# The last expert's step put in the order of the other experts, with its turn inside the down products of the expert ahead

## The diff under test

The last expert's step takes gate, up and down in the order of the loop, with the weights loaded in that order. The hidden activations are made by VectorE within the step. TensorE does three of the four slabs of the down product of the expert ahead, then turns the last expert's hidden activations, then does the fourth slab, and then the last expert's own down product. The parts of the turned activations go to `x_hi` and `x_lo`, because `h_hi` and `h_lo` are still read; the last product goes to `proj_ps`, because `pT_ps` holds the output of the expert ahead. ScalarE makes the high part after the first of the last four slabs, VectorE the low part after the second. The output of the expert ahead is copied out (`act_y`), for its scatter, after ScalarE's last slab. The core of the diff:

```diff
@@ sp: loads @@
-                        self.load(sp, "step", e1 - 1, i, order=(0, 2, 1))
+                        self.load(sp, "step", e1 - 1, i)
@@ TensorE @@
+            def pe_last_down(self, pe, e):
+
+                pe.wait_ge(self.h_lo, after(e))
+                pe.wait_ge(self.silued, after(e))
+                self.product(pe, "step", e + 1, 0, proj_ps, x_hi, x_lo)
...
-                    self.pe_gate(pe, "step", e1 - 1)
-                    self.pe_down(pe, e1 - 1, e1 - 2, NS)
-                    self.pe_up(pe, "step", e1 - 1, 2 * NS)
+                    self.pe_gate_up(pe, "step", e1 - 1)
+                    self.pe_down(pe, e1 - 1, e1 - 2, 2 * NS, range(NS - 1))
                     self.pe_turn_h(pe, e1 - 1, last_one=True)
-                    self.pe_down(pe, e1, e1 - 1, 0)
+                    self.pe_down(pe, e1 - 1, e1 - 2, 2 * NS, range(NS - 1, NS))
+                    self.pe_last_down(pe, e1 - 1)
@@ ScalarE @@
-                    if i == 2 * NS + 2 and not x_next:
-                        self.act_y(act, l, e - 1, e, 2 * NS - 1)
...
                     for i in range(NS):
                         self.split_hi(act, "step", e1, i)
-                        if i == 2:
-                            self.act_h(act, e1 - 1)
+                        if i == 0:
+                            self.act_h(act, e1 - 1, x_hi)
+                    self.act_y(act, l, e1 - 2, e1 - 1, 3 * NS - 1)
@@ VectorE @@
-                    if i == 2 * NS + 2 and x_next:
-                        self.dve_x(dve, l, e + 1)
+                    if i == 2 * NS + 2:
+                        if x_next:
+                            self.dve_x(dve, l, e + 1)
                         self.dve_hid(dve, "step", e)
...
                         self.split_lo(dve, "step", e1, i)
-                        if i == 2:
-                            self.dve_hid(dve, "step", e1 - 1, 3 * NS - 1)
-                            self.dve_h_lo(dve, e1 - 1)
+                        if i == 1:
+                            self.dve_h_lo(dve, e1 - 1, x_hi, x_lo)
```

More of the change, by code:

```diff
@@ L1995, in lo, with load @@
                 return w_lo[self.raw_slot(run, i)][:]
-            def load(self, sp, run, e, i, first=False, order=(0, 1, 2)):
-                m, s = order[i // NS], i % NS
+            def load(self, sp, run, e, i, first=False):
+                m, s = divmod(i, NS)
                 src = (w_gate, w_up, w_down)[m].rearrange("l e k n -> (l e) k n")[e - (m == 2)]
@@ L2056, in split_lo, with product @@
                                   ALU.subtract).then_inc(self.w_lo, 1)
-            def product(self, pe, run, e, i0, bank, a_hi, a_lo):
-                for i in range(i0, i0 + NS):
+            def product(self, pe, run, e, i0, bank, a_hi, a_lo, slabs=range(NS)):
+                for i in range(i0 + slabs[0], i0 + slabs[-1] + 1):
                     pe.wait_ge(self.w_lo, after(self.number(run, e, i)))
@@ L2092, in pe_gate_up, with pe_down @@
                 self.pe_up(pe, run, e, NS)
-            def pe_down(self, pe, run_e, e, i0):
+            def pe_down(self, pe, run_e, e, i0, slabs=range(NS)):
                 pe.wait_ge(self.h_lo, after(e))
                 pe.wait_ge(self.y_out, after(e - 1))
-                self.product(pe, "step", run_e, i0, pT_ps, h_hi, h_lo)
+                self.product(pe, "step", run_e, i0, pT_ps, h_hi, h_lo, slabs)
+            def pe_last_down(self, pe, e):
+                pe.wait_ge(self.h_lo, after(e))
+                pe.wait_ge(self.silued, after(e))
+                self.product(pe, "step", e + 1, 0, proj_ps, x_hi, x_lo)
             def pe_turn_h(self, pe, e, last_one=False):
@@ L2131, in act_x, with act_h @@
                 act.activation(x_hi[:], self.xeT, ACT.Copy).then_inc(self.x_hi, 1)
-            def act_h(self, act, e):
+            def act_h(self, act, e, hi=h_hi):
                 act.wait_ge(self.h_turned, after(e))
-                act.activation(h_hi[:].rearrange("p (b c) t -> p b (c t)", b=2), o_ps[:, :, 0:4 * CAP], ACT.Copy).then_inc(self.h_hi, 1)
+                act.activation(hi[:].rearrange("p (b c) t -> p b (c t)", b=2), o_ps[:, :, 0:4 * CAP], ACT.Copy).then_inc(self.h_hi, 1)
             def act_silu(self, act, run, e):
@@ L2200, in dve_x_lo, with dve_h_lo, dve_hid @@
                 dve.tensor_tensor(x_lo[:], self.xeT, x_hi[:].bitcast(F32), ALU.subtract).then_inc(self.x_lo, 1)
-            def dve_h_lo(self, dve, e):
+            def dve_h_lo(self, dve, e, hi=h_hi, lo=h_lo):
                 dve.wait_ge(self.h_hi, after(e))
-                dve.tensor_tensor(h_lo[:].rearrange("p (b c) t -> p b (c t)", b=2), o_ps[:, :, 0:4 * CAP],
-                                  h_hi[:].bitcast(F32).rearrange("p (b c) t -> p b (c t)", b=2), ALU.subtract).then_inc(self.h_lo, 1)
-            def dve_hid(self, dve, run, e, i_last=2 * NS - 1):
+                dve.tensor_tensor(lo[:].rearrange("p (b c) t -> p b (c t)", b=2), o_ps[:, :, 0:4 * CAP],
+                                  hi[:].bitcast(F32).rearrange("p (b c) t -> p b (c t)", b=2), ALU.subtract).then_inc(self.h_lo, 1)
+            def dve_hid(self, dve, run, e):
                 dve.wait_ge(self.silued, after(e))
-                dve.wait_ge(self.used, after(self.number(run, e, i_last)))
+                dve.wait_ge(self.used, after(self.number(run, e, 2 * NS - 1)))
                 dve.wait_ge(self.h_turned, after(e - 1))
@@ L2374, in act_y @@
                 for half in range(2):
-                    act.activation(y_hi[:CAP, half * 512:(half + 1) * 512], pT_ps[:CAP, half], ACT.Copy,
+                    act.activation(y_hi[:CAP, half * 512:(half + 1) * 512], proj_ps[:CAP, half], ACT.Copy,
                                    scale=gateT[:CAP, self.e:self.e + 1]).then_inc(tail_y_hi, 1)
@@ L2400, in dve_y @@
                     dve.wait_ge(tail_y_hi, 2 * self.l + half + 1)
-                    dve.scalar_tensor_tensor(y_lo[:CAP, s], pT_ps[:CAP, half], gateT[:CAP, self.e:self.e + 1], y_hi[:CAP, s].bitcast(F32),
+                    dve.scalar_tensor_tensor(y_lo[:CAP, s], proj_ps[:CAP, half], gateT[:CAP, self.e:self.e + 1], y_hi[:CAP, s].bitcast(F32),
                                              ALU.mult, ALU.subtract).then_inc(experts.y_out if half else tail_y_lo, 1)
```

## The computation

```python
def expert_choice_ffn(h, router, w_gate, w_up, w_down):
    ...
    cap = CAPACITY_FACTOR * T // N_EXPERTS
    xt = h.reshape(T, D)
    aff = jax.nn.softmax((xt @ router).astype(jnp.float32), axis=-1)
    gate, idx = lax.top_k(aff.T, cap)
    xe = xt[idx]
    hid = jax.nn.silu(jnp.einsum('ecd,edf->ecf', xe, w_gate)) * jnp.einsum('ecd,edf->ecf', xe, w_up)
    ye = jnp.einsum('ecf,efd->ecd', hid, w_down) * gate[..., None].astype(h.dtype)
    out = jnp.zeros_like(xt).at[idx.reshape(-1)].add(ye.reshape(-1, D))
    return out.reshape(Bn, S, D)

def trunk(...):
    for layer in range(DEPTH):
        ...
        x = x + mix
        x = x + expert_choice_ffn(rms_norm(x, ln_ffn_g[layer]), router[layer], w_gate[layer], w_up[layer], w_down[layer])
    return rms_norm(x, final_g)
```

## The kernel as it stood

| what | value |
|---|---|
| median of 3 runs | 2328.97 us (2325.11 to 2329.16) |
| the profiled execution | 2326.07 us, its span 2324.2 us |
| TensorE busy | 2160.7 us, 93% of the span |
| VectorE busy | 1488.2 us, 64% |
| ScalarE busy | 1277.7 us, 55% |
| granted TensorE clock, 2284.0 to 2289.2 us, as a share of full | 0.76 |
| the same, 2289.2 to 2294.0 us | 0.55 |
| the same, 2294.0 to 2302.5 us | 1.00 |
| landing of a reload of 1024 KB, median of 6 | 7.2 us |

### Profiler output for the unedited kernel

One profiled execution on the slowest core, in us unless ns is written; L12 is line 12 of the kernel. 1 busy time (PEld: TensorE's weight loads), 2 busy tenths in 40 slices (PEclk: granted clock), 3 DMA queues, 4 the chain that ended last, 5 costly groups with the idle time before them and its releaser, 6 DMA issues. The chain is left out here.

```text
span 2324.2 us, 32682 instructions
## 1 busy us (share of the span) xinstructions
PE 2160.7 (93%) x11688; PEld 1644.8 (71%) x11688; DVE 1488.2 (64%) x2064; ACT 1277.7 (55%) x1620; POOL 352.2 (15%) x260
## 2 busy tenths in 40 slices
PE   4999989999969999999997999998969999999997
PEld 3888876666847777777765888886856777777774
DVE  4122035555578889889874345445478888888986
ACT  4233144445257777767755345335436777777774
POOL 1312223000001221221203000100000221221210
PEclk9999979999979999999997999999979999999998
DMA  4311131000299999999971011011159999999993
GB/s 134 89 49 51 37 124 58 24 1 28 92 372 395 383 387 390 382 388 391 381 296 50 24 46 61 25 32 73 64 210 402 387 389 391 381 387 393 384 387 136
DMA packets 139605, 503.90 MB, mean 217 GB/s; under 512 B 14935, under 2 KB 23511, under 8 KB 136196
## 3 DMA queue, kind: packets, MB, share of 16 engines
q1 hardware_dynamic: 132292, 477.39, 53.3%
q0 software_dynamic: 6944, 24.38, 4.6%
q10 hardware_dynamic: 288, 1.05, 0.1%
HBM read 472.77 MB, written 31.52 MB: 217 GB/s over the span
## 5 line engine op out<-in xcount | busy, mean ns | idle before, releaser
L2055 DVE TENSOR_TENSOR w_lo<-arena,w_hi_more 128x2048 fp32r<-128x2048 f32 x192 | 431.3, 2287 | 121.5 <-ACT w_hi_more L2051 121.5
L2055 DVE TENSOR_TENSOR w_lo<-arena,w_hi 128x2048 fp32r<-128x2048 f32 x192 | 433.0, 2284 | 22.0 <-ACT w_hi L2051 19.7
L2051 ACT ACTIVATE w_hi<-arena 128x2048 fp32r<-128x2048 f32 x192 | 355.8, 1904 | 21.4 <-PE proj_ps L2069 12.7
L2051 ACT ACTIVATE w_hi_more<-arena 128x2048 fp32r<-128x2048 f32 x192 | 356.4, 1903 | 3.4 <-DMA arena<-w_up 3.1
L746 ACT ACTIVATE arena<-proj_ps 128x512 f32<-128x512 f32 (+6 forms) x78 | 40.0, 513 | 233.5 <-PE proj_ps L732 218.2
L2069 PE MATMUL proj_ps<-w_lo,x_hi 128*96 128x512 f32 x512 | 161.9, 397 | 0.0
L2069 PE MATMUL pT_ps<-w_lo,h_hi 128*96 128x512 f32 x512 | 161.1, 396 | 0.0
L2069 PE MATMUL score_ps<-w_lo,x_hi 128*96 128x512 f32 x512 | 159.8, 393 | 0.0
L657 ACT ACTIVATE arena<-pT_ps 128x512 f32<-128x512 f32 (+3 forms) x140 | 74.8, 534 | 146.3 <-PE pT_ps L592 145.7
L748 DVE COPY arena<-proj_ps 128x256 f32<-128x256 f32 (+6 forms) x44 | 22.5, 512 | 178.4 <-PE proj_ps L732 174.1
L2272 POOL COPY moe_scatter_idx<-idxT 96x1 uint32 (+1 forms) x30 | 5.4, 180 | 812.6 <-ACT arena L2148 812.6
(11 more groups left out here) (250 smaller groups left out, 4867.7 us busy)
## 6 DMA issues: line engine op xcount, KB each, us to landing
arena<-w_gate SPq DMA_DIRECT2D x128, 1024.0 KB, 8.5
arena<-w_up SPq DMA_DIRECT2D x128, 1024.0 KB, 8.2
arena<-w_down SPq DMA_DIRECT2D x128, 1024.0 KB, 6.8
aT<-w_a SPq DMA_DIRECT2D x12, 1024.0 KB, 5.2
arena<-w_c SPq DMA_DIRECT2D x12, 1024.0 KB, 4.8
arena<-w_out SPq DMA_DIRECT2D x2, 4096.0 KB, 16.4
residual_rows<-x SPq DMA_DIRECT2D x12, 512.0 KB, 2.6
arena<-residual_rows SPq DMA_DIRECT2D x6, 1024.0 KB, 7.2
```

The costliest lines, as they stand in the source:

```text
L2051: act.activation(self.hi(run, i), self.raw[:, slot], ACT.Copy).then_inc(self.w_hi, 1)
L2055: dve.tensor_tensor(self.lo(run, i), self.raw[:, self.raw_slot(run, i)], self.hi(run, i).bitcast(F32), ALU.subtract).then_inc(self.w_lo, 1)
```

## Forecast, written ahead of the run

TensorE was taken to bound the kernel, waiting only at the end of each layer's experts; between about 2.7 us gained if the clock falls and 7.1 us if it holds, it took 3.5 us: 2325.5 us, range 2320.5 to 2329.8 us.

## Timing with the edit

About level: a run takes 0.39% more time than it did.

The changed kernel takes 2336.13 us (median of 7 runs, 2333.91 to 2339.70) against 2328.97 us (7 runs, 2325.11 to 2329.36). The ratio is 1.0039 with an interval of 1.0029 to 1.0049: slower by 0.39%, outside the range and on the other side.

The account below looks back on a forecast made before the run.

Parts of the forecast that it names:

- the turn is hidden only in part: End of each layer's experts: TensorE still waits about 3.0 us after the turn; the gap shrinks from 5.04 to about 3.7 us.
- the clock would likely fall: Last down product: a 3 us wait likelier lowers the clock, leaving it near 13.3 us; otherwise another 2.2 us gained per layer.
- The expert step's gain: Last expert's step: 1.3 us a layer from TensorE's smaller gap, plus 2.2 us a layer if the clock holds.
- the sum: Both layers: about 2.7 us gained if the clock falls, 7.1 us if it holds; 3.5 us taken.
- that case: Each layer's tail: later scatter delays the reloaded rows, some 5 us a layer, time 2334 us; slower by over 0.2% given 0.08.

## Looking back

### Why the prediction was wrong

**The main cause.** The change makes the output of the second-last expert late: its copy-out begins 15.1 us later in the step, 11.8 us of it because its down product now ends behind the up product, 3.3 us because the copy-out stands behind ScalarE's last slabs. Its scatter, the reload that waits for the scatter, and the loads that stand behind the reload in the same queue are late with it; the first weights of the next mixer and the final gain then hold the tail, in which the last output is split, added to the reloaded rows and normed. In the tail of the first layer ScalarE waits 6.5 us for the mixer's weights, with the roots of the norm behind that wait in its program order, and from the last output's low part to the first root it takes 14.36 us in place of 7.05 us: 7.3 us lost. In the second layer VectorE waits 4.7 us for the final gain, and from the same point to the end it takes 25.32 us in place of 20.97 us: 4.35 us lost. With those loads alone moved ahead of the reload the changed kernel took 2324.70 us where the kernel before took 2326.76 us (ratio 0.9990), and with the late reload alone the kernel before took 2338.05 us (ratio 1.0047). One removes the loss, the other makes it without the rest of the change.

**The forecast that the turn is hidden only in part was right.** It had TensorE still wait about 3.0 us for the low part of the activations; it waited 3.12 us in each layer.

**The forecast that the clock would likely fall was right.** The granted clock of the changed kernel in the second layer (columns: stretch, length, busy time of TensorE, its weight loads, VectorE, ScalarE and GpSimd, the granted clock, the DMA share, GB/s):

```profile
2289.20:2292.00 2.80, 2.77 (x12) 1.61 (x10) 0.13 (x1) 2.78 (x3) 0.00 (x0) 1.00 0.01 3
2292.00:2295.10 3.10, 0.01 (x1) 0.02 (x1) 3.10 (x3) 3.10 (x2) 0.00 (x0) 0.91 0.00 0
2295.10:2298.00 2.90, 2.90 (x7) 2.01 (x8) 2.90 (x2) 1.32 (x2) 0.78 (x1) 0.50 0.00 0
2298.00:2302.00 4.00, 4.00 (x18) 2.78 (x18) 1.43 (x1) 0.00 (x0) 2.34 (x1) 1.00 0.26 23
```

After the wait TensorE ran at half clock for 2.9 us, and the last product took 12.64 us (2295.09 to 2307.73 us) where it took 13.30 us before.

**The expert step's gain was right, and somewhat larger.** The forecast was 1.3 us a layer with the fall of the clock and 3.5 us without. From the scatter that ends the loop (GpSimd's copy of its indices) to the low part of the last output the trace shows 50.02 us in place of 52.26 us in the first layer and 49.77 in place of 51.69 us in the second: gains of 2.2 and 1.9 us. In the second layer 1.24 us are the gap (turn and wait 0.68 + 3.12 us in place of 5.04 us), as forecast, and the rest is the last product, which the forecast left at 13.3 us. That rest is not steady: with the output copied out sooner, and the same order on TensorE, the profiled execution gained only 0.5 us in that step.

**The step that failed is the tail, which the sum put at nothing.** The sum held only TensorE's gap, and took the tail as it was; the tails lost 7.3 and 4.35 us. The forecast did see that the scatter comes later and that the reload waits for it. But it asked only whether the reloaded rows come in time for the additions, put their loss at some 5 us a layer, named 2334 us as the time of that case and gave slower a chance of 0.08. (Two layers of 5 us on its own 2325.5 us are 2335.5 us; and it compared the rows' 22 us after the turn with an end of the last product at 17 us, which has the product at full clock, though it held a fall for likelier. The product ended 18.5 us after the turn.) The measured time lies near 2334 us, but not by that mechanism: the rows were not what was late. In the second layer the first of the three reloads landed 20.5 us after the turn, about as forecast, but the last output is split before anything is added, and the first addition began at 20.9 us. In the first layer the reloads landed 4.8 to 9.0 us after their issues from 1218.74 us on, and the first two additions ran without waiting for them, the first with under 1 us to spare. Late was what follows the reload in the queue's program order. The queue waits at the reload for the scatter, so nothing behind it can be issued: the mixer's weights went out at 1220.17 us, 1.4 us after the reload. They need only that the last slab ahead of the last product has been used, and went out at 1206.34 us when they were moved ahead. The Trainium skill says in "DMA: Bandwidth & Descriptors", section "Anatomy of one DMA", that DMA engines do not wait on semaphores and that any such wait happens on the issuing sequencer before dispatch; the trace agrees, with nothing issued by the load queue between the scatter's start at 1212.01 us and the reload at 1218.74 us.

Once issued, these loads also have 3 MB of rows ahead of them. The mixer's first weights (1 MB) landed 11.0 us after their issue, and 4.7 us after it when moved ahead; the final gain 9.9 us against 3.6 us. The Trainium skill says in "DMA: Bandwidth & Descriptors", section "Queues, rings and completion order", that on each engine descriptors are consumed in ring order; the trace agrees, by those 11.0 and 4.7 us. This is not new with the change: in the kernel before, where the reload also stood ahead of them, they took 9.2 and 8.7 us, but were issued early enough.

**The sum of what the trace shows.** Tails +7.31 and +4.35 us, steps -2.24 and -1.92 us, in all +7.50 us; measured +7.16 us between the medians. That these agree so well is in part luck, for the two profiled executions differ by 9.6 us. The rest lies in stages whose instructions are the same: the changed kernel is 2.20 us ahead when the first layer's last step begins (1172.62 against 1174.82 us) and loses 4.30 us from the first layer's tail to the second layer's last step (1021.71 against 1017.41 us).

**What stays open.** With the loads moved ahead the two steps' gain of 4.2 us should be left, less 0.5 us by which the second layer's tail was longer there (21.45 against 20.97 us), but the medians give 2.06 us (interval about 0.2 to 4.4 us). In the profiled execution of that kernel the lead is 4.0 us when the second layer's mixer begins (GpSimd's first bias addition at 1258.19 against 1262.17 us) and gone at the first load of the second layer's experts (1711.74 against 1711.63 us), in a stage whose instructions are the same. The granted clock there is 0.97 against 1.00 over 1396 to 1460 us. The stage took 449.5 us in the profiled execution of the kernel before and 452.8 to 453.6 us in those of the four other kernels, also where only the reload was late. Whether the profiled execution of the kernel before was lucky there, or a shift in time brings such falls, no run here tells.

### What to carry to other kernels

Before moving an instruction later, follow what its result releases through the program order of every queue that waits for it: all that stands behind the wait is moved as well, whether it depends on it or not. Loads that need only a free buffer belong ahead of a load that must wait for a store to land. When a step on the critical path is shortened, what used to have 20 us of slack behind it has to be timed again, here 21.5 us that became 3.0 us.

### What the runs showed of the hardware that was not expected

The scatter, an indirect DMA issued by GpSimd, took longer in GpSimd's queue in the new place: 2.67 us in the first layer and 2.34 us in the second, where the same instruction took 1.46 us in the kernel before, and the copy of its indices 0.78 in place of 0.18 us (first layer, before and then after):

```profile
1197.54 0.18 POOL L2272 COPY moe_scatter_idx<-idxT 96x1 uint32<-96x1 uint32 x1 [20.22 <-ACT arena L2148]
1198.55 1.46 POOL L2275 DMA_INDIRECT residual_rows<-arena,moe_scatter_idx  x1 [0.82 <-POOL moe_scatter_idx L2272]
...
1210.40 0.78 POOL L2277 COPY moe_scatter_idx<-idxT 96x1 uint32<-96x1 uint32 x1 [35.28 <-ACT arena L2154]
1212.01 2.67 POOL L2280 DMA_INDIRECT residual_rows<-arena,moe_scatter_idx  x1 [0.82 <-POOL moe_scatter_idx L2277]
```

From the scatter's start to the reload it was 6.73 us (1212.01 to 1218.74 us) against 5.45 us (1198.55 to 1204.00 us). In the new place VectorE was splitting a slab at the same time (from 1208.86 us on), in the old place it stood idle from 1197.05 to 1199.31 us, while GpSimd copied the indices and began the scatter. With the output copied out sooner VectorE was at work too, and the copy took 1.03 us and the scatter 3.54 us. The rows of three kernels agree in this; that VectorE's work is the cause was not tried by itself.
